# Experts in order of their token count: three passes of 128 slots, the others of 64 slots with unsplit fp32 products

## What was changed

The number of tokens of each expert is known on the chip once the router has run. Expert 0 is taken first, and the other seven follow in falling order of their counts. The first pass (expert 0) has 64 slots ("thin"), the next three have 128 ("wide"), the last four have 64. Then come extra passes, all thin: one for each begun 64 tokens of an expert beyond its 64 or 128, at most five. SyncE reads the number of the expert of each pass from a table that VectorE makes during the first pass.

A wide pass computes as before. A thin pass takes the weights from the ring as they are, with no rounding and no remainder: 64 slots are the stationary operand, in plain fp32, and two products go to the two halves of the array's columns (`tile_position`), the left with one range of 512 weight columns and the right with the next (512, or 256 in the last). The results lie in the two halves of a bank's partitions. It has three pairs of ranges for gate and up in place of six ranges, and one accumulator for the down projection. A ring slot is then released by TensorE's use. The modulation step of VectorE that prepares the router also moves behind the first attention step of layer 1, and the first waits of some VectorE rows are narrowed.

```diff
@@ -236,8 +236,7 @@
         else:
             for j in range(4):
                 t.add(("ht", j), "dve")
-            for j in range(2):
-                t.add(("ga0", j), "dve")
+            t.add(("ga0",), "act")
     return t
 
 
...
+NT = NR // 2
+
+
+def pass_tiles(kind, following):
+
+    out = []
+    if kind == WIDE:
+        for r in range(NR):
+            out += [(("g", r), "act"), (("u", r), "dve"), (("hT", r - 1) if r else ("selT",), "dve")]
+        out += [(("hT", NR - 1), "dve"), (("dn", 0), "dve"), (("dn", 1), "dve")]
+    else:
+        for r in range(NT):
+            out += [(("g", r), "act"), (("hT", r - 1) if r else ("selT",), "dve"), (("u", r), "dve")]
+        out += [(("hT", NT - 1), "dve"), (("dn", 0), "dve")]
+    if following == WIDE:
+        return out + [(("ga", 0), "dve"), (("ga", 1), "dve")]
+    return out + [(("ga", 0), "act")]
+
+
...
+def pass_slabs(kind):
 
     out = []
-    for r in range(NR):
-        for m in "gu":
-            out += [(m, r, i) for i in range(KD * range_width(r) // SLAB)]
+    if kind == WIDE:
+        for r in range(NR):
+            for m in "gu":
+                out += [(m, r, i) for i in range(KD * range_width(r) // SLAB)]
+    else:
+        for r in range(NT):
+            for m in "gu":
+                for i in range(KD // 2):
+                    out.append((m, 2 * r, i))
+                    if i * 2 * range_width(2 * r + 1) % SLAB == 0:
+                        out.append((m, 2 * r + 1, i * 2 * range_width(2 * r + 1) // SLAB))
     return out + [("dn", k) for k in range(KF)]
 
 
-PASS_SLABS = plan_pass_slabs()
-N_PS = len(PASS_SLABS)
-assert N_PS % SLOTS == 0
...
+
+
 PARTS = 6
 assert N_PS % PARTS == 0
-PARTS_HI = NR + 4
 TURN_AT = 4
 LATE = 2
-MAX_EXTRA = 3
+MAX_EXTRA = 5
+N_WIDE = 3
 N_PASSES = NE + MAX_EXTRA
+
+
+OWN_BEFORE = N_ADA_TILES * (2 * KD - 1)
+
...
+LAST_LARGE = LARGE.after(N_WIDE - 1, WIDE, THIN)
+SMALL = LAST_LARGE.after(1, THIN, THIN)
+N_SMALL = NE - 1 - N_WIDE
+
+
+def stretch_of(n):
+
+    if n == 0:
+        return FIRST, 0
+    if n < N_WIDE:
+        return LARGE, n - 1
+    if n == N_WIDE:
+        return LAST_LARGE, 0
+    return SMALL, n - 1 - N_WIDE
 
 
 LEVEL_HALVES = ({0: (2, 0), 1: (2, 1), 3: (3, 0), 5: (3, 1)}, {0: (4, 0), 2: (4, 1), 4: (5, 0)})
...
+        def slot_free(eng, g, j, i):
+
+            if g.kind == WIDE:
+                eng.wait_ge(lo_made, i * N_PS + (g.split0 + j + 1))
+            else:
+                pass_used(eng, g, j, i)
...
+            with eng.Fori(0, N_WIDE - 1) as i:
+                body(LARGE, i)
+            body(LAST_LARGE, 0)
+            with eng.Fori(0, N_SMALL) as i:
+                body(SMALL, i)
             extra_passes(eng, body)
 
...
-            def again(i):
-                rest(i, picked(i - (NE - 1)))
-                head(i + 1, picked(i - (NE - 2)))
+            for n in range(NE):
+                g, i = stretch_of(n)
+                if n == 1:
+                    sp.wait_ge(extra_ready, 1)
+                expert = picked(n) if n else 0
+                for j in range(N_PS):
+                    if j >= SLOTS:
+                        slot_free(sp, g, j - SLOTS, i)
+                    elif n:
+                        was, w = stretch_of(n - 1)
+                        slot_free(sp, was, N_PS - SLOTS + j, w)
+                    else:
+                        sp.wait_ge(*used_at[MOE_SLAB0 + j - SLOTS])
+                    pass_load(g, j, expert)
+
...
+            def head(i, expert):
+                for j in range(PARTS):
+                    slot_free(sp, SMALL, N_PS - SLOTS + j, i - 1)
+                    pass_load(SMALL, j, expert)
+
...
+            def gather_half(opened, chunks):
+
+                for c in chunks:
+                    for b in range(2):
+                        m = pe.matmul(opened[:, c * HALF:(c + 1) * HALF], ht[:, b, c * P:(c + 1) * P],
+                                      sel[:, b, 0:HALF], start=(b == 0), stop=(b == 1))
+                return m
+
             pe.wait_ge(sel_ready, 1)
+            opened = open_tile(("ga0",))
             for j in range(2):
                 emptied(pe, ("ht", 2 * j + 1))
-                gather(open_tile(("ga0", j)), j)
+                m = gather_half(opened, range(4 * j, 4 * j + 4))
+            close(m)
 
             pe.wait_ge(zeros_made, 1)
...
+            def gather_next(g, i):
+
+                pe.wait_ge(sel_ready, i + (g.first + 2))
+                if g.following == WIDE:
+                    for j in range(2):
+                        gather(pass_open(g, ("ga", j), i), j)
+                else:
+                    close(gather_half(pass_open(g, ("ga", 0), i), range(KD)))
+
+            def pass_open(g, name, i):
...
+            def thin_pass(g, i):
+                def slab(name):
+                    return pass_slab_in(pe, g, g.slabs.index(name), i)
+
+                def used(m, name):
+                    if closes(THIN, name) is None:
+                        m.then_inc(slab_used, 1)
                     else:
-                        was = same[-1]
-                        c = EXPERT_TILES[was][1]
-                        pe.wait_ge(free[c], i * EX[c] + (BEFORE[c] - EX[c] + rank_in(c, was)))
-                    return banks[X_BANKS[PASS_BANK[name]]]
-
+                        close(m)
+
+                def turn(r):
+                    bank = pass_open(g, ("hT", r), i)
+                    pass_emptied(pe, g, ("u", r), i)
+                    for c in range(4):
+                        n = P if c * P < range_width(2 * r + 1) else HALF
+                        m = pe.transpose(bank[:, c * P:c * P + n], hs[0:n, r % 2, c * P:(c + 1) * P], ident[0:n, 0:n])
+                    close(m)
+
+                pass_begun(pe, g, i)
+                for r in range(NT):
+                    w = range_width(2 * r + 1)
+                    for mat in "gu":
+                        bank = pass_open(g, (mat, r), i)
+                        for k in range(KD):
+                            left = (mat, 2 * r, k // 2)
+                            right = (mat, 2 * r + 1, k * w // SLAB)
+                            if k % 2 == 0:
+                                s_left = slab(left)
+                            if k * w % SLAB == 0:
+                                s_right = slab(right)
+                            c0, c1 = k % 2 * 512, k * w % SLAB
+                            m = pe.matmul(bank[0:HALF, :], xe[:, k, :], s_left[:, c0:c0 + 512],
+                                          start=(k == 0), stop=(k == KD - 1), tile_position=(0, 0))
+                            if k % 2:
+                                used(m, left)
+                            m = pe.matmul(bank[HALF:P, 0:w], xe[:, k, :], s_right[:, c1:c1 + w],
+                                          start=(k == 0), stop=(k == KD - 1), tile_position=(0, HALF))
+                            if c1 + w == SLAB:
+                                used(m, right)
+                        if mat == "g" and r:
+                            turn(r - 1)
+                        elif mat == "g":
+                            turned_rows(g, i, pass_open(g, ("selT",), i))
+                acc = pass_open(g, ("dn", 0), i)
+                for k in range(KF):
+                    if k == TURN_AT:
+                        turn(NT - 1)
+                    if k % 8 == 0:
+                        pass_emptied(pe, g, ("hT", k // 8), i)
+                    s = slab(("dn", k))
+                    pe.matmul(acc[0:HALF, :], hT[:, k, :], s[:, 0:512], start=(k == 0), stop=(k == KF - 1),
+                              tile_position=(0, 0))
+                    m = pe.matmul(acc[HALF:P, :], hT[:, k, :], s[:, 512:1024], start=(k == 0), stop=(k == KF - 1),
+                                  tile_position=(0, HALF))
+                    used(m, ("dn", k))
+                gather_next(g, i)
+                pass_emptied(pe, g, ("dn", 0), i)
+                for k in range(KD):
+                    out = banks[Y_BANKS[k // 2]][:, k % 2 * SEG:(k % 2 + 1) * SEG]
+                    c, rows_ = slice(k % 4 * P, (k % 4 + 1) * P), selt_half[:, k // 4 * SEG:(k // 4 + 1) * SEG]
+                    pe.matmul(out, ye_lo[:, c], rows_, start=False, stop=False)
+                    m = pe.matmul(out, ye_hi[:, c], rows_, start=False, stop=False)
+                m.then_inc(y_full, 1)
+
+            def wide_pass(g, i):
                 def pass_slab(slab):
-                    n = PASS_SLABS.index(slab)
-                    pe.wait_ge(lo_made, i * N_PS + (n + 1))
+                    n = g.slabs.index(slab)
+                    pe.wait_ge(lo_made, i * N_PS + (g.split0 + n + 1))
                     return w_hi[:, n % PARTS, :], w_lo[:, n % PARTS, :]
 
                 def product(out, a_hi, a_lo, w, cols, start, stop):
...
+            def high(g, n, i):
+
+                slab = pass_slab_in(act, g, n, i)
+                if g.kind == WIDE and n >= PARTS:
```

(219 more changed lines are left out.)

308 lines of the change are left out of this document (150 added, 158 removed).

## The computation

```python
def moe_swiglu(h, w_router, w_gate, w_up, w_down):
    logits = jnp.einsum('btd,de->bte', h, w_router).astype(F32)
    top_v, top_i = lax.top_k(logits, TOP_K)
    top_w = jax.nn.softmax(top_v, axis=-1)
    gates = jnp.sum(jax.nn.one_hot(top_i, N_EXPERTS, dtype=F32) * top_w[..., None], axis=-2)
    y = jnp.zeros(h.shape, F32)
    for e in range(N_EXPERTS):
        y = y + gates[..., e:e + 1] * swiglu(h, w_gate[e], w_up[e], w_down[e]).astype(F32)
    return y.astype(h.dtype)
```

## Where the time went without the edit

| | |
|---|---|
| median of 3 runs | 1954.45 us (1952.2 to 1957.85) |
| the profiled execution's own time | 1952.17 us |
| its span | 1950.4 us |
| TensorE matmul busy | 1888.3 us (97%) |
| TensorE weight load busy | 1542.3 us (79%) |
| VectorE busy | 1371.2 us (70%) |
| ScalarE busy | 1121.7 us (58%) |
| read from HBM | 440.58 MB, 226 GB/s over the span |
| mean granted TensorE clock | 0.991 |

### Its profile

One profiled execution on the slowest core, in us unless ns is written; L12 is line 12 of the kernel. 1 busy time (PEld: TensorE's weight loads), 2 busy tenths in 40 slices (PEclk: granted clock), 3 DMA queues, 4 the chain that ended last, 5 costly groups with the idle time before them and its releaser, 6 DMA issues.

```text
span 1950.4 us, 29178 instructions
## 1 busy us (share of the span) xinstructions
PE 1888.3 (97%) x9998; PEld 1542.3 (79%) x9998; DVE 1371.2 (70%) x1826; ACT 1121.7 (58%) x1483; POOL 0.5 (0%) x5
## 2 busy tenths in 40 slices
PE   6999989999999999998899999999999999999997
PEld 2877755988888889886487888888888888888886
DVE  6345778643333335457668999898989898989897
ACT  4233467342222224334547878787878787878785
POOL 0000000000000000000000000000000000000000
PEclk9999999999999999999999999999999999999998
DMA  9554700122232222355327989998989898989893
GB/s 369 184 184 180 263 33 1 64 94 83 77 129 97 77 91 92 114 162 222 119 78 270 367 307 370 339 370 329 372 329 369 325 379 321 378 325 378 332 367 148
DMA packets 128337, 443.04 MB, mean 227 GB/s; under 512 B 14688, under 2 KB 22624, under 8 KB 128224
## 3 DMA queue, kind: packets, MB, share of 16 engines
q1 hardware_dynamic: 128224, 441.68, 61.3%
HBM read 440.58 MB, written 1.05 MB: 226 GB/s over the span
## 4 chain that ended last, share of the span: by engine, by line
PE 90%; DVE 5%; ACT 2%; DMA 1%; issue 1%; SPq 0%; DVEq 0%; ACTq 0%
PE bank L1340 14%; PE bank L1342 14%; PE bank L1341 14%; PE bank L932 6%; PE bank L930 6%; PE bank L931 6%; PE bank L871 3%; PE bank L872 3%; PE bank L873 3%; PE bank L1161 2%; PE bank L1199 2%; PE bank L1304 2%; PE bank L907 2%; DMA ring<-in_ada 1%; DVE region L2009 1%; PE bank L850 1%
## 5 line engine op out<-in xcount | busy, mean ns | idle before, releaser
L2280 DVE TENSOR_TENSOR w_lo<-ring,w_hi 128x1024 fp32r<-128x1024 f32 x600 | 718.5, 1223 | 62.1 <-ACT w_hi L1718 28.3
L1718 ACT ACTIVATE w_hi<-ring 128x1024 fp32r<-128x1024 f32 x600 | 631.9, 1060 | 154.6 <-PE bank L1342 149.4
L1340 PE MATMUL bank<-w_lo,xe_hi 128*128 128x512 f32 (+1 forms) x864 | 325.3, 377 | 2.2 <-DVE xe_lo L2373 1.1
L1342 PE MATMUL bank<-w_hi,xe_lo 128*128 128x512 f32 (+1 forms) x864 | 321.3, 372 | 0.0
L1341 PE MATMUL bank<-w_hi,xe_hi 128*128 128x512 f32 (+1 forms) x864 | 321.2, 372 | 0.0
L1440 ACT ACTIVATE f_hi<-ring 128x1024 fp32r<-128x1024 f32 x76 | 70.1, 944 | 235.9 <-PE bank L932 235.8
L1340 PEld LDWEIGHTS bank<-w_lo,xe_hi 128*128 128x128 f32 x864 | 162.8, 188 | 29.7 <-issue 1.5
L1342 PEld LDWEIGHTS bank<-w_hi,xe_lo 128*128 128x128 f32 x864 | 162.7, 188 | 28.6
L1341 PEld LDWEIGHTS bank<-w_hi,xe_hi 128*128 128x128 f32 x864 | 162.9, 189 | 26.7
L1340 PE MATMUL bank<-w_lo,hT_hi 128*128 128x512 f32 x396 | 155.8, 394 | 0.0
L1342 PE MATMUL bank<-w_hi,hT_lo 128*128 128x512 f32 x396 | 154.4, 390 | 0.0
(11 more groups left out here) (327 smaller groups left out, 3159.1 us busy)
## 6 DMA issues: line engine op xcount, KB each, us to landing
ring<-in_moe SPq DMA_DIRECT2D x600, 512.0 KB, 5.5
ring<-in_ada SPq DMA_DIRECT2D x96, 512.0 KB, 7.3
ring<-in_ffn SPq DMA_DIRECT2D x60, 512.0 KB, 3.5
ring<-in_win SPq DMA_DIRECT2D x50, 512.0 KB, 4.6
ring<-in_wo SPq DMA_DIRECT2D x16, 512.0 KB, 8.2
x<-in_x SPq DMA_DIRECT2D x4, 1024.0 KB, 11.1
ring<-in_ffn SPq DMA_DIRECT2D x16, 192.0 KB, 2.4
out_x<-h SPq DMA_DIRECT2D x4, 256.0 KB, 2.4
```

The source lines that it names most:

```text
L1340: pe.matmul(out, a_hi, w[1][:, cols], start=start, stop=False)
L1342: return pe.matmul(out, a_lo, w[0][:, cols], start=False, stop=stop)
L1718: act.activation(w_hi[:, n % PARTS, :], ring[:, raw % SLOTS, :], ACT.Copy).then_inc(hi_made, 1)
L2280: dve.tensor_tensor(w_lo[:, n % PARTS, :], ring[:, raw % SLOTS, :], plain(w_hi[:, n % PARTS, :]), ALU.subtract).then_inc(lo_made, 1)
```

## Expected

Thin passes were taken as DMA-bound: 76 (first), 296 (three wide), 76 (next thin), 365 (last four) and 8 us make 821 against 888, so 1887 us; with router work worth a microsecond or two, 1885 us, range 1860 to 1978.

## Measured

Faster: a run takes 4.2% less time than it did.

The changed kernel takes 1872.51 us (median of 4 runs, 1872.23 to 1873.35) against 1953.63 us (4 runs): ratio 0.9582, 95% interval 0.9565 to 0.9599, 81 us less. The profiled execution spans 1870.6 us. The prediction was 1885 us in a range of 1860 to 1978 us.

A forecast was written before the change was run, and what follows sets the result against it.

The forecast's parts named there:

- thin passes would be bound by the loads: Thin expert passes: TensorE's products, 73 us or half that, stay under 91 us of slab loads, so DMA sets the pass.
- the side-by-side form would buy nothing visible: Thin-pass product pairs: one after another 73 us, side by side half; either is under the loads' 91 us.
- the term of 73 us: TensorE time of a thin pass: 140 fp32 products at 0.52 us each, one after another.
- there would be one extra pass: Expert passes: exactly one expert has over 128 tokens, so again eight passes and one extra; the case behind 1885 us.
- a second extra pass would turn the result: Expert 0 or fourth largest other over 64 tokens: all weights again, 91 us more, 1978 us; chance of slower 0.31.
- The price of a thin pass, 91 us: Slab loads of one thin pass: 66 slabs of 512 KB, 34.6 MB, at 379 GB/s.
- The last four passes: Final four thin passes of the expert stage, bound by loads: 365 us together.
- The first pass, 76 us: Expert 0's thin pass: finds 11 slabs in the ring and needs 55 more, 76 us.
- The first thin pass behind the wide ones: Thin pass after the three wide ones, during which the ring fills: 76 us.
- The wide passes, 296 us: Three wide passes after the first pass: 296 us as before, while the ring fills.
- The handovers and the end: Around the expert passes: some 8 us for handovers, the tables and the end.
- the sum: All expert passes with one extra: 821 us where nine passes of 98.7 us took 888, 67 us less.

## Afterwards

### Why the prediction was right in its direction, and where its steps missed

**The main cause.** Before, each of nine passes over an expert's weights was set by TensorE: three fp32r products 0.227 us apart for every 512 columns of 128 slots, 99 us a pass, while the loads ran at 352 GB/s and could have gone faster. After, six of the nine passes have 64 slots and plain fp32 products, two side by side; a pair takes 0.86 us, the whole pass needs 69 us of TensorE (measured with half the bytes loaded: the kernel then took 1781.84 us), and so the loads set it, 34.6 MB at 409 GB/s, 85 us. Five such passes took 425 us where five had taken 495, the first 84 us instead of 99, and the three wide ones 303 us instead of 297: together 79 us of the 81 measured. The passes also began 1 us earlier. What the moved router step and the narrowed waits won by themselves was not measured.

**That thin passes would be bound by the loads: right.** The profile shows TensorE 88% busy in them, which reads like a TensorE limit. Halving the bytes with all products kept took 91 us off, so it wasn't. A matmul's record is longer (0.59 us) than the distance to the next (0.43 us), and so the busy share overstates the load: the 70 product pairs of 0.86 us are 60 us, TensorE's other work in a pass is 9 us, and the two are 81% of an 85 us pass.

**That the side-by-side form would buy nothing visible: wrong.** The prediction took 0.52 us for an fp32 product with 512 moving columns, by dividing the busy time of the attention scores by the number of their records, and got 73 us of TensorE for a pass with the halves one after another, under the 91 us it gave the loads. But a plain fp32 product leaves two records. The group of thin products counts 576 records in six passes, 96 a pass, where the code issues 48. One product takes 0.86 us, so the term of 73 us should have been 114 us: 124 products of 512 columns, and 16 of 256 at half the time. With the two halves put on the same 64 columns of the array, and the loads and the number of products kept, a thin pass took 123 us and the kernel 2106.11 us, 153 us more than before the change. The side-by-side form is thus a condition of the gain. The Trainium skill, in "FP8 and Floating Point Precision" under "TensorE Precision Notes", says that a true fp32 product makes four passes through the array. An estimate from it, with one column in each cycle at 2.4 GHz, is 4 x 512 columns in 0.853 us; the trace agrees, with 0.86 us at a granted clock of 1.00. In "TensorE: Matmul & The Clock Gate", "Part 3: Packing small matmuls — row/col tiling", it says that matmuls on different tiles of the array start some 4 ns apart and overlap. The trace agrees on the overlap; the two halves start 0 to 40 ns apart in it.

**That there would be one extra pass: right, by little and by luck.** The counts, computed with the reference's router, are 32, 63, 148, 16, 62, 67, 43 and 81 tokens. Expert 0 has 32. Experts 2, 7 and 5 get the wide passes, the next has 63 of its 64 slots filled, and only the expert with 148 tokens needs a second pass. The warning that a second extra pass would turn the result was sound: with the sort taken out, two more passes came and the kernel took 2038.62 us. Its price was 83 us a pass, not the 91 us of the prediction. The sort keeps the number of passes at nine, and that is as much a condition of the gain as the cheaper pass. The trace before showed only that one expert has over 128 tokens; the profile could not tell the rest, so that this came out as forecast was a property of the data and not of the argument.

**The price of a thin pass, 91 us: too high.** It was worked out from 379 GB/s, the fullest stretch of 50 us before, whose DMA share of 0.99 looked like a limit. Slices of 10 us inside it moved from 345 to 403 GB/s, most likely because the ring was full at times. In thin passes the loads run at 409 GB/s, and with ScalarE and VectorE kept busy beside them (about half of the time, on data of their own) the kernel took 1872.6 us, the same as without. The last four passes took 86 us each, 343 us in place of 365. The Trainium skill, in "DMA: Bandwidth & Descriptors" under "Bandwidth", gives 425 GB/s for a load of 16 MB issued from GpSimd with the neighbouring core idle, and some 358 GB/s with both cores streaming. This one-core trace, with loads of 512 KB issued from SyncE, is nearer the first with 409 GB/s.

**The first pass, 76 us: too low.** The prediction let the loads run from the first product on. But the ring was full then, and the SyncE queue issued its next loads only from 1041.4 us, as TensorE freed slots. It also left out the time between the last load and the next pass (the last products, a gather of 3.8 us and 2 us of output). It took 84 us. The first thin pass behind the wide ones, also put at 76 us because it too finds a full ring, took 82 us by VectorE's output rows (1422.4 and 1504.6 us).

**The wide passes, 296 us: too low by 7 us.** Their products come 0.233 us apart, not 0.227. The likely cause is an address: a longer table had moved the operands behind it in SBUF by 32 bytes, and the same move in the kernel before, with nothing else changed, cost it 26 us (1978.86 us) and gave it the same wider spacing. In the changed kernel itself this is not shown, and what exactly the condition is stays open: eight more unused integers, which bring the buffer to a multiple of 64 bytes, left the changed kernel at 1872.35 us.

The misses partly cancel: the five last thin passes came out at 425 us instead of 441, and the first pass and the wide ones at 387 us instead of 372. The handovers and the end, which the sum counted as 8 us more, are inside these measured figures. So the passes came to 813 us where the sum had 821, and nine passes before took 891.6 us where it had 888. These two are most of the 12.5 us between 1885 and 1872.5 us.

### What to carry to other kernels

When the loads have slack under a TensorE-bound stage, cheaper products are worth only the distance to the loads' own time, so take that from a stretch where the engine waits for DMA, or from short slices, and not from a mean over stretches in which the ring may be full. A DMA share near 1.00 is no proof of a limit: here it was 1.00 beside 351 GB/s and 1.03 beside 409. Count the records of a product against the code before dividing a busy time by them: a plain fp32 product has two. Where work is packed by counts that depend on the data, write down what one more pass costs; here two more were twice the whole gain.

### What the runs showed of the hardware that had not been expected

- An fp32 product with 64 stationary columns and 512 moving ones takes 0.86 us at a granted clock of 1.00, in two records of 0.43 us. Two of them on the two halves of the array's columns take 0.86 us together; on the same half they take 1.71 us.
- Slab loads of 512 KB run at 409 GB/s on one core, also with ScalarE 59% and VectorE 50% busy on SBUF.
- Moving a kernel's later buffers by 32 bytes in their partition made it 1.29% slower (1.13% to 1.45%), with fp32r products 0.233 us apart in place of 0.227 us.
